# Two Fourier loops: z's spectrum is copied from its bank in place of the filter's, and the inverse runs one step behind

### What is the reference?

```python
def bidir_fft_conv(z, h_fwd, h_bwd, skip):
    L, C = h_fwd.shape
    k = jnp.concatenate([h_fwd.at[0].add(h_bwd[0]),
                         jnp.zeros((1, C), jnp.float32),
                         h_bwd[:0:-1]], axis=0)
    kf = jnp.fft.rfft(k, axis=0)
    zf32 = z.astype(jnp.float32)
    zf = jnp.fft.rfft(zf32, n=2 * L, axis=1)
    y = jnp.fft.irfft(zf * kf[None], n=2 * L, axis=1)[:, :L]
    return (y + zf32 * skip.astype(jnp.float32)).astype(z.dtype)

# in hyena_mixer
    z = v
    z = x1 * bidir_fft_conv(z, filt[:, 0, 0], filt[:, 0, 1], skip[0])
    z = x2 * bidir_fft_conv(z, filt[:, 1, 0], filt[:, 1, 1], skip[1])
```

### What was edited?

ScalarE copies z's spectrum (512 columns) into zS, one step ahead, in place of k's (1024 columns) into KS. VectorE's product reads k in its two banks and z from zS. TensorE's order in a step is now k(g), inverse(g-1), z(g+1), and k waits for the product of the step before, which frees banks 0 and 1. Bank 4 is evicted by ScalarE in all steps; in the second loop VectorE did every other one.

```diff
-            def loop_products(o, g):
+            def loop_k(o, g):
                 n, m, ab = 32 * o + g, 16 * o + g // 2, g % 2
                 pe.wait_ge(Ak_ld[m % 4], 16 * (m // 4 + 1))
-                wait_past(pe, lp_ke, n)
+                wait_past(pe, lp_m, n)
                 pe.matmul(psb(0), FT[:, g, 0:128], Ak[m % 4][:, ab, :], start=True, stop=False)
                 pe.matmul(psb(0), sel[:, o, :], skipHL, start=False, stop=True)
                 pe.matmul(psb(1), FT[:, g, 128:256], Ak[m % 4][:, ab, :], start=True, stop=True).then_inc(lp_k, 1)
+
+            def loop_z(o, g):
+                n, m, ab = 32 * o + g, 16 * o + g // 2, g % 2
                 pe.wait_ge(Az_ld[m % 4], 16 * (m // 4 + 1))
-                wait_past(pe, lp_m, n - 1)
+                wait_past(pe, lp_ze, n - 1)
                 pe.matmul(psb(2 + n % 2), FT[:, g, 64:192], Az[m % 4][:, ab, :], start=True, stop=True).then_inc(lp_z, 1)
 
             def loop_inverse(o, g):
                 n = 32 * o + g
                 pe.wait_ge(lp_m, n + 1)
-                if o == 0:
-                    wait_past(pe, lp_e1, g)
-                elif g >= 1:
-                    pe.wait_ge(lp_be[(g - 1) % 2], (g - 1) // 2 + 1)
+                wait_past(pe, lp_e1, n)
...
             def second_loop():
                 pe.wait_ge(st_e, 32)
+                loop_z(1, 0)
                 for g in range(34):
-                    if g >= 2:
-                        loop_inverse(1, g - 2)
                     if g < 32:
-                        loop_products(1, g)
+                        loop_k(1, g)
+                    if 1 <= g < 33:
+                        loop_inverse(1, g - 1)
+                    if g < 31:
+                        loop_z(1, g + 1)
                     gate_slot(18 + g)
...
-            def loop_evict_k(o, g):
+            def loop_evict_z(o, g):
                 n = 32 * o + g
-                ac.wait_ge(lp_k, n + 1)
+                ac.wait_ge(lp_z, n + 1)
                 wait_past(ac, lp_m, n - 1)
-                ac.copy(out=KS[n % 2].rearrange("p a b -> p (a b)"), in_=psp(0)).then_inc(lp_ke, 1)
+                ac.copy(out=zS[n % 2], in_=psb(2 + n % 2)).then_inc(lp_ze, 1)
...
             def second_loop():
+                loop_evict_z(1, 0)
                 for g in range(34):
-                    if g >= 2 and g % 2 == 0:
-                        loop_evict_b(1, g - 2)
-                    if g < 32:
-                        loop_evict_k(1, g)
+                    if g < 31:
+                        loop_evict_z(1, g + 1)
+                    if 1 <= g < 33:
+                        loop_evict_b(1, g - 1)
                     gate_slot(18 + g)
...
             def loop_product(o, g):
                 n = 32 * o + g
-                ve.wait_ge(lp_ke, n + 1)
-                ve.wait_ge(lp_z, n + 1)
+                ve.wait_ge(lp_ze, n + 1)
+                ve.wait_ge(lp_k, n + 1)
                 wait_past(ve, lp_b, n - 1)
-                z = PS[:, 2 + n % 2:3 + n % 2, :].broadcast_to([128, 2, 512])
-                tt(Pr[n % 2], z, KS[n % 2], ALU.mult).then_inc(lp_m, 1)
+                z = zS[n % 2].rearrange("p (a b) -> p a b", a=1).broadcast_to([128, 2, 512])
+                tt(Pr[n % 2], PS[:, 0:2, :], z, ALU.mult).then_inc(lp_m, 1)
...
             def second_loop():
                 for g in range(34):
-                    if g >= 2 and g % 2 == 1:
-                        loop_evict_b(1, g - 2)
                     if g < 32:
                         loop_product(1, g)
                     gate_slot(18 + g)
```

More of the change, by code:

```diff
@@ L181, in build_program @@
         Ak = ring(156, 4, [128, 2, 512], BF16)
-        KS = ring(164, 2, [128, 2, 512], F32)
+        zS = ring(164, 2, [128, 512], F32)
         Pr = ring(172, 2, [128, 2, 512], BF16)
@@ L234, in build_program @@
         Az_ld, Ak_ld, Bst_st, Bld_ld = sems("Az_ld", 4), sems("Ak_ld", 4), sems("Bst_st", 2), sems("Bld_ld", 4)
-        lp_k, lp_z, lp_ke, lp_m, lp_b = map(sem, ("lp_k", "lp_z", "lp_ke", "lp_m", "lp_b"))
-        lp_e1, lp_be = sem("lp_e1"), sems("lp_be", 2)
+        lp_k, lp_z, lp_ze, lp_m, lp_b = map(sem, ("lp_k", "lp_z", "lp_ze", "lp_m", "lp_b"))
+        lp_e1 = sem("lp_e1")
         iv_p, iv_w, zo_t, zo_cp = map(sem, ("iv_p", "iv_w", "zo_t", "zo_cp"))
@@ L286, in convolution_loop @@
                         load_Az(o, q + 4)
-                    if o == 0:
[L288 to L291, removed]
+                    sp.wait_ge(lp_e1, 2 * m + 2)
                     sp.dma_start(out=rows_of(Bd[o], q), in_=Bst[m % 2]).then_inc(Bst_st[m % 2], 16)
@@ L658, in first_loop_and_third_projection @@
                 pe.wait_ge(st_e, 16)
+                loop_z(0, 0)
                 for g in range(34):
-                    if g >= 2:
-                        loop_inverse(0, g - 2)
                     if g < 32:
-                        loop_products(0, g)
+                        loop_k(0, g)
+                    if 1 <= g < 33:
+                        loop_inverse(0, g - 1)
+                    if g < 31:
+                        loop_z(0, g + 1)
                     if g < 24 and g % 4 < 2:
@@ L729, in second_loop @@
                 pe.wait_ge(st_e, 32)
+                loop_z(1, 0)
                 for g in range(34):
-                    if g >= 2:
-                        loop_inverse(1, g - 2)
                     if g < 32:
-                        loop_products(1, g)
+                        loop_k(1, g)
[3 more added lines that the diff above has]
+                        loop_z(1, g + 1)
                     gate_slot(18 + g)
             def second_result():
-                pe.wait_ge(lp_be[1], 16)
+                pe.wait_ge(lp_e1, 64)
                 for t in range(52, 56):
@@ L986, in loop_evict_b @@
                 wait_past(ac, Bst_st[m % 2], 16 * (m // 2))
-                ac.copy(out=Bst[m % 2][:, n % 2, :], in_=psb(4)).then_inc((lp_e1, lp_be[0])[o], 1)
+                ac.copy(out=Bst[m % 2][:, n % 2, :], in_=psb(4)).then_inc(lp_e1, 1)
             def first_loop_and_third_projection():
+                loop_evict_z(0, 0)
                 for g in range(34):
-                    if g >= 2:
-                        loop_evict_b(0, g - 2)
-                    if g < 32:
-                        loop_evict_k(0, g)
+                    if g < 31:
+                        loop_evict_z(0, g + 1)
+                    if 1 <= g < 33:
+                        loop_evict_b(0, g - 1)
                     if g < 24 and g % 4 == 2:
```

### What did one profiled run look like?

One profiled execution on the slowest core, in us unless ns is written; L12 is line 12 of the kernel. 1 busy time (PEld: TensorE's weight loads), 2 busy tenths in 40 slices (PEclk: granted clock), 3 DMA queues, 4 the chain that ended last, 5 costly groups with the idle time before them and its releaser, 6 DMA issues.

```text
span 1345.2 us, 17189 instructions; the slowest of 8 cores (1334.9 to 1345.2 us)
## 1 busy us (share of the span) xinstructions
PE 1147.0 (85%) x5432; PEld 497.1 (37%) x5432; DVE 486.8 (36%) x746; ACT 657.0 (49%) x983; POOL 44.2 (3%) x56
## 2 busy tenths in 40 slices
PE   1358888687887767887799999999999999999997
PEld 0232333243222322223344444444444444444443
DVE  3664444243444435566443434853010020011002
ACT  4975666474455545566422223778216405604610
POOL 0020000001000011000110100000000000000000
PEclk9999999798898878789799999999999999999999
DMA  8479112922933549923796563577215224413401
GB/s 240 111 166 136 59 59 64 187 102 53 175 118 105 172 128 160 207 74 103 154 186 92 75 98 114 213 205 238 92 63 183 99 77 159 141 63 125 141 17 47
DMA packets 110342, 168.21 MB, mean 125 GB/s; under 512 B 23083, under 2 KB 72461, under 8 KB 108943
## 3 DMA queue, kind: packets, MB, share of 16 engines
q1 hardware_dynamic: 62192, 136.45, 31.3%
q0 software_dynamic: 48064, 30.67, 18.2%
HBM read 157.92 MB, written 54.53 MB: 158 GB/s over the span
## 4 chain that ended last, share of the span: by engine, by line
PE 68%; DMA 9%; ACT 8%; issue 7%; DVE 6%; SPq 1%; DVEq 0%; ACTq 0%
PE ps L825 16%; PE ps L810 16%; PE ps L577 6%; DVE arena L1139 4%; PE ps L773 4%; PE ps L777 4%; DMA bd<-arena 3%; PE ps L763 2%; PE ps L767 2%; DMA arena<-x 2%; DMA dk<-arena 2%; PE ps L788 2%; PE ps L683 2%; ACT arena L980 2%; PE ps L684 2%
## 5 line engine op out<-in xcount | busy, mean ns | idle before, releaser
L810 PE MATMUL ps<-arena 128*128 128x512 bf16 x1024 | 225.4, 379 | 3.2 <-ACT arena L1089 2.1
L825 PE MATMUL ps<-arena 128*128 128x512 bf16 x1024 | 221.7, 379 | 0.0
L1136 DVE TENSOR_TENSOR arena<-ps,arena 128x1024 bf16<-128x1024 f32 (+1 forms) x128 | 122.4, 957 | 216.5 <-ACT arena L854 103.2
L854 ACT ACTIVATE arena<-ps 128x512 bf16<-128x512 f32 (+1 forms) x208 | 124.1, 597 | 138.5 <-PE ps L773 88.8
L1148 DVE RECIPROCAL stats<-stats 128x1 f32<-128x1 f32 (+2 forms) x60 | 9.6, 160 | 408.6 <-ACT stats L854 408.6
L825 PEld LDWEIGHTS ps<-arena 128*128 128x128 bf16 x1024 | 100.2, 98 | 120.8
L810 PEld LDWEIGHTS ps<-arena 128*128 128x128 bf16 x1024 | 99.4, 98 | 122.2 <-issue 5.1
L857 ACT ACTIVATE tabj<-ps 128x1024 bf16<-128x1024 f32 x32 | 32.8, 1024 | 211.2 <-PE ps L825 198.3
L577 PE MATMUL ps<-arena 128*128 128x512 bf16 x384 | 101.1, 412 | 7.6 <-DVE arena L1139 4.7
L854 ACT ACTIVATE ps<-ps 128x512 f32<-128x512 f32 x128 | 74.7, 584 | 47.6 <-PE ps L810 47.2
L1136 DVE TENSOR_TENSOR arena<-arena 128x512 bf16<-128x512 f32 (+4 forms) x88 | 83.2, 945 | 14.5 <-DVE arena L1139 5.4
(11 more groups left out here) (135 smaller groups left out, 1344.6 us busy)
## 6 DMA issues: line engine op xcount, KB each, us to landing
arena<-wff_bf_scratch SPq DMA_DIRECT2D x64, 512.0 KB, 3.4
arena<-x SPq DMA_DIRECT2D x32, 512.0 KB, 10.5
wff_bf_scratch<-w_ff POOLq DMA_DIRECT2D x16, 512.0 KB, 31.0
dk<-arena SPq DMA_DIRECT2D x32, 256.0 KB, 2.1
arena<-dk SPq DMA_DIRECT2D x32, 256.0 KB, 5.8
dz<-arena SPq DMA_DIRECT2D x32, 256.0 KB, 2.1
arena<-dz SPq DMA_DIRECT2D x32, 256.0 KB, 4.7
bd<-arena SPq DMA_DIRECT2D x32, 256.0 KB, 2.2
```

The lines of the kernel that those rows point to most:

```text
L810: m = pe.matmul(psb(ff1_bank(tb, f)), w1b[n % 3][:, k, (f % 2) * 128:(f % 2) * 128 + 128], hnT[:, k, tb * 512:(tb + 1) * 512], start=(k == ...
L825: m = pe.matmul(psb(2 * s + half), fT[:, f, q * 128:(q + 1) * 128], wff2[:, f, half * 512:(half + 1) * 512], start=(f == 0), stop=(f == 31))
L854: return ac.activation(out=o, in_=in_, func=func, bias=bias, scale=scale)
L1136: return ve.tensor_tensor(out=o, in0=a, in1=b, op=op)
```

### What were the times without the change?

| What | Value |
|---|---|
| median of 3 runs | 1351.81 us (1345.47 to 1450.5) |
| profiled execution | 1346.8 us, span of its slowest core 1345.2 us |
| busy share of PE, DVE, ACT | 85%, 36%, 49% |
| 321 to 435 us, most of the first loop | PE 92.2, DVE 53.8, ACT 62.7 us busy; granted clock 0.89 |
| 520 to 616 us, most of the second loop | PE 74.6, DVE 54.1, ACT 55.2 us busy; granted clock 0.86 |
| DMA in those two stretches | share 0.49 and 0.66 |
| table loads of ScalarE, 510 to 612 us | 7, of 1283 ns each |

### Faster or slower?

The edit hardly moved the run time (+0.48%).

The changed kernel is 0.5% slower: 1356.8 us (median of 10 runs) against 1349.96 us, ratio 1.0048, 95% interval 1.0028 to 1.0069. The change was forecast to take 6 us off; it added about 7. The chip has a second, slower state (1450 us and more here), into which two of these ten runs and one of the ten before fell, and the ratio is of the other runs.

A forecast was written before the change was run, and what follows sets the result against it. Each step's chain through k's banks, their release and the next k was taken to bound the loops, with stores early in loop two. +2 +1 -1 -8 = -6 us on 1351.8; given the 1346.8 profiled execution, 1343 us, range 1328 to 1358.

The forecast's parts named there:

- The 24 steps that carry the projection: Loop one: a ScalarE copy leaves the chain, but two evictions precede the projection's activation; break-even, 0 to 2 us lost.
- The product takes 1.22 us in either form: Both loops: k's bank pair waits for VectorE's product, taken as 1.22 us.
- Without other work a step goes from 2.32 to 2.55 us: Last eight steps of loop one: the ring becomes product plus k, 0.23 us more a step, 2 us lost.
- The first part of loop two: Early loop two: 13 us stores to bd set the pace, 16.7 us per four steps; shorter tail gives back about 1 us.
- The second part of loop two: Last 17 steps: z copied a step ahead hides ScalarE's gating work, VectorE loses 16 evictions; 8 us back of roughly 60.
- The rival: Every k waits for VectorE's projection and gating work; 0.3 us more in 64 steps, 19 us, about 1368 us; no separate chance.

### Why was the prediction wrong?

The main cause: in the first loop the change puts ScalarE's activation of the projection on the chain, since the two evictions ahead of it, of z and of the inverse, now wait for matmuls that TensorE makes behind k (before, k's copy stood ahead of it, and the eviction of an inverse made ahead of k); and it makes TensorE's next k wait for VectorE's product, so that this delay reaches TensorE. The 24 steps with the projection took 92.9 us instead of 83.4. With nothing altered in the changed kernel but the activation put ahead of the two evictions, they took 79.8 us, and the kernel went from 1.0048 to 0.9934 of the time before. With k copied again, so that k no longer waited for the product, they took 83.6 us although the activation still came late. Neither of the two costs the loop anything without the other.

The measured 1356.8 us lies within the stated range of 1328 to 1358 us, but not for the reasons given: the sum pointed the other way.

Point by point:

- The 24 steps that carry the projection were called break-even, 0 to 2 us lost: this is the step that failed; they lost 9.5 us. It was right that the activation has to wait for two later evictions while a copy of k leaves the chain: from k to the convolution's first part the change lost 0.6 us a unit, and the segment ahead of it became 0.4 us shorter. What was missed is the other end of the unit. Six matmuls (k, inverse, z) used to run ahead, while VectorE was at the product and the second part. Now they begin only when the product is over, and the median time from the second part's end to the next unit's matmuls went from 0.27 to 1.69 us.
- The clock was left out of that step. TensorE idled 2.5 us before these six matmuls and mostly ran them with starts about 0.43 us and more apart, which is the 1.2 GHz level for 512 columns; at the 2.4 GHz level they start 0.22 us apart. The granted clock of 321 to 395 us, mean of eight cores, was 0.946 before, 0.850 after, and 0.955 with the activation moved ahead, where the idle time was 0.9 us. At the fast level the same six matmuls nearly fit beside the second part, and the gap is 0.46 us. The changed kernel shows this by itself: on its slowest core, at the end of the fifth unit, the idle time was 2.50 us as in the others, the matmuls ran fast, and the gap was 0.46 us. So k's wait at the fast level costs about 0.2 us a unit (0.46 against 0.27), and the slow level makes the rest. As an estimate from the gaps of one core (three of 1.69, one of 1.48, one of 0.46 us), that rest is 4.7 us of the 9.5. No run held the clock fixed, so that the idle time brings the slow level is what the traces suggest and not shown by itself. The Trainium skill, "TensorE: Matmul & The Clock Gate", section "A second HAM failure mode: psum-queue depth-cycling", says that small idle times between groups of matmuls can make the clock swing between its levels. These traces agree, with 0.850 against 0.955, though not after every such idle time.
- The product takes 1.22 us in either form: right, 1.23 us with k read in its banks and z from SBUF, 1.223 with the roles the other way round. The Trainium skill, "VectorE: DVE Perf Modes", section "The perf-mode tier table (the rule you actually need)", gives a product of two tensors with any operand in PSUM one and the same tier. The trace agrees, with these two numbers.
- Without other work a step goes from 2.32 to 2.55 us, 2 us lost at the end of loop one: the step was right (2.56 us), the sum was not: the stretch from k of step 24 to the last inverse took 23.3 us after 23.1. The inverse is one step behind and not two, so there is one step less to wait for, which was forgotten and pays for it. The clock blurs the stretch: on the slowest core its last steps ran at the slow rate, and with the activation moved ahead, where they did not, it took 21.1 us.
- The first part of loop two is set by stores of 13 us; 1 us gained: the stores are still what sets it (11 to 16 us each while the converting transfers run, four steps in 16.2 to 18.8 us). But 3.2 us were lost up to step 16, of which the 1.3 behind the first inverse are within the spread of the cores. The other 1.9 arise before the first inverse: z's first matmul now leads TensorE's queue and waits for its load, so that k and its successors, which used to be done by then, follow it.
- The second part of loop two gives back 8 us: right in kind, 5.0 us in size (the cores give 60 to 69 us after, 64 to 72 before, so the size is rough). The gain is due to z being copied in place of k: with k copied again, in the new order, loop two took 152.2 us and not 142.9 (that execution took 5.6 us more than its kernel's median; the timed runs give, as an estimate, some 8 us in place of 9.3).
- The rival, that VectorE's other work enters k's ring through the new wait, had the right wait and priced it at 19 us over 64 steps. It came true only in loop one, where it met a late activation.

The terms together: +10.3 us up to the end of loop one (+3 forecast), -1.8 in loop two (-9 forecast), -1.0 in all other stretches, +7.5 in sum in the profiled executions, and about 7 slower in the timed runs. With the change made in loop two alone the kernel took 1348.21 us, ratio 0.9984 (0.9962 to 1.0007), which bears out that the loss lies in loop one; the gain in loop two is too small to be told from nothing by the timed runs.

### What carries over to other kernels?

When an engine's job in a loop is swapped for a shorter one issued elsewhere, list what stands behind it in that engine's queue, since engines run in order: here a 1.2 us activation had k's copy and the eviction of an older inverse ahead of it, and afterwards two evictions of matmuls that TensorE makes only behind k, and its old place was worth more than the 0.4 us saved on each copy. When a bank is freed by its consumer and not by a copy, ask what the producer could do ahead before and can't now, and follow the chain round to the next unit, not only to the next consumer. Place first, in each step, the work that another engine's chain needs next.

### What was not expected of the hardware?

Idle times of TensorE of 2.5 us, once in four steps of loop one, went with a granted clock of 0.850 over 74 us; with 0.9 us in their place it was 0.955. Matmuls behind the long ones mostly started 0.43 us and more apart, the ones behind the short ones 0.2 to 0.3 us. A wait of 1.75 us of VectorE for ScalarE thus came to more than itself: 13.1 us over the 24 steps, 2.2 us a unit, although the faster kernel's second unit was held by stores. By the medians, which leave those stores out, a unit takes 15.8 us in the changed kernel and 12.1 with the activation ahead.

A store of 256 KB to bd took 2.1 to 2.3 us in most of loop one and 11 to 16 us beside six converting transfers of another queue, early in loop two.
